# Output projection of a decoder layer: third and fourth weight slab taken tile by tile, with the norms beside later products

## What was changed

The products are taken in another order, `seq`: slabs 0 and 1 over all nine tiles as before; then slab 2 and after it slab 3 over tiles 0 to 2; then, for each of tiles 3 to 8, slab 2 and slab 3 one after the other. A tile is complete behind its product (3, t). Three tables say behind which product a tile's transposes (`turn`, TensorE), its norm (`divide`, VectorE) and its modulation (`modulate`, VectorE) are issued. GpSimd splits the FFN's first slab (`first + 4`) when product (2, 8) is done, ahead of the subtraction for tile 6; before, it did so when the 27 products of the first three slabs were done, ahead of all the subtractions. What the engines compute is the same.

```diff
--- before.py
+++ after.py
@@ -2436,7 +2436,15 @@
     nc, A, ps = K.nc, K.A, K.ps
     first = W.span["out"][0]
     shift, scale = K.modT[:, 2, :, :], K.modT[:, 3, :, :]
-    LAST = 3 * 9
+    seq = [(s, t) for s in range(2) for t in range(9)] + [(s, t) for s in (2, 3) for t in range(3)]
+    seq += [(s, t) for t in range(3, 9) for s in (2, 3)]
+    upto = {x: i + 1 for i, x in enumerate(seq)}
+    turn_behind = {(3, 2): (0,), (2, 3): (1,)}
+    turn_behind.update({(3, t + 1): (t,) for t in range(2, 7)})
+    moved_behind = {(3, 3): (0,), (3, 4): (1, 2)}
+    moved_behind.update({(3, t): (t - 2,) for t in range(5, 9)})
+    divided_behind = {(3, 1): 0, (3, 2): 1}
+    divided_behind.update({(2, t): t - 1 for t in range(3, 9)})
     with ExitStack() as ctx:
         def sb(name, shape, dt=F32):
             return ctx.enter_context(nc.sbuf_tensor(name, shape, dt))
@@ -2469,8 +2477,11 @@
 
         @block.gpsimd
         def _(pool):
-            W.split_stage(pool, "out", lambda i: (gemm, 9 * (i + 1)))
+            for s in range(1, 4):
+                W.split_slab(pool, first + s, (gemm, upto[s - 2, 8]) if s >= 2 else None)
             for t in range(TT):
+                if t == 6:
+                    W.split_slab(pool, first + 4, (gemm, upto[2, 8]))
                 cols = token_cols(t)
                 pool.wait_ge(h_hi_done, t + 1)
                 nc.gpsimd.tensor_tensor(lo[:, :, cols], merged[:, :, cols], hi[:, :, cols].bitcast(F32),
@@ -2484,7 +2495,7 @@
 
             def square(t):
                 r = rows_of(t)
-                act.wait_ge(added, LAST + t + 1)
+                act.wait_ge(added, upto[3, t])
                 if t:
                     act.wait_ge(squared, t)
                 nc.scalar.activation(sq[0:r, :], x[0:r, t, :], ACT.Square,
@@ -2521,20 +2532,20 @@
                                                  xn[:, t % 2, P * k:P * k + P], K.ident[:])
                     mm.then_inc(turned, 1)
 
-            for s in range(4):
+            for u, (s, t) in enumerate(seq):
                 wh, wl = W.pair(first + s)
-                pe.wait_ge(W.split, first + s + 1)
-                for t in range(9):
-                    u, cols = 9 * s + t, token_cols(t)
-                    if s == 0:
-                        pe.wait_ge(split, t + 1)
-                    if u >= 4:
-                        pe.wait_ge(part_done, u - 3)
-                    product(nc, ps[0:rows_of(t), u % 4, 0:256], [(hi[:, k, cols], lo[:, k, cols], wh[:, k, :], wl[:, k, :])
-                                                                 for k in range(KB)]).then_inc(gemm, 1)
-                    if s == 3 and t >= 3:
-                        turn(t - 3)
-            for t in range(6, 9):
+                if t == 0:
+                    pe.wait_ge(W.split, first + s + 1)
+                cols = token_cols(t)
+                if s == 0:
+                    pe.wait_ge(split, t + 1)
+                if u >= 4:
+                    pe.wait_ge(part_done, u - 3)
+                product(nc, ps[0:rows_of(t), u % 4, 0:256], [(hi[:, k, cols], lo[:, k, cols], wh[:, k, :], wl[:, k, :])
+                                                             for k in range(KB)]).then_inc(gemm, 1)
+                for m in turn_behind.get((s, t), ()):
+                    turn(m)
+            for t in range(7, 9):
                 turn(t)
 
         @block.vector
@@ -2572,25 +2583,21 @@
             rest(1)
             dve.wait_ge(gate_in, 32)
             dve.wait_ge(x_in, 16 * 9)
-            for s in range(4):
-                for t in range(9):
-                    r, u = rows_of(t), 9 * s + t
-                    cols = slice(256 * s, 256 * s + 256)
-                    if s == 0 and t + 2 < 9:
-                        rest(t + 2)
-                    dve.wait_ge(gemm, u + 1)
-                    v.tensor_tensor(part[0:r, u % 2, :], ps[0:r, u % 4, 0:256], gate[0:r, t // TT, cols], ALU.mult)\
-                        .then_inc(part_done, 1)
-                    dve.wait_ge(part_done, u + 1)
-                    v.tensor_tensor(x[0:r, t, cols], x[0:r, t, cols], part[0:r, u % 2, :], ALU.add).then_inc(added, 1)
-                    if s == 3:
-                        if t >= 1:
-                            divide(t - 1)
-                        if t >= 4:
-                            modulate(t - 4)
+            for u, (s, t) in enumerate(seq):
+                r, cols = rows_of(t), slice(256 * s, 256 * s + 256)
+                if s == 0 and t + 2 < 9:
+                    rest(t + 2)
+                dve.wait_ge(gemm, u + 1)
+                v.tensor_tensor(part[0:r, u % 2, :], ps[0:r, u % 4, 0:256], gate[0:r, t // TT, cols], ALU.mult)\
+                    .then_inc(part_done, 1)
+                dve.wait_ge(part_done, u + 1)
+                v.tensor_tensor(x[0:r, t, cols], x[0:r, t, cols], part[0:r, u % 2, :], ALU.add).then_inc(added, 1)
+                if (s, t) in divided_behind:
+                    divide(divided_behind[s, t])
+                for m in moved_behind.get((s, t), ()):
+                    modulate(m)
             divide(TT)
-            for t in range(5, TT):
-                modulate(t)
+            modulate(7)
             cols = slice(SEQ, NT)
             dve.wait_ge(turned, 2 * TT + 1)
             v.tensor_tensor(hs[:], ps[:, 4, 0:64].rearrange("p (k s) -> p k s", k=KB), scale[:, :, 1:9], ALU.mult).then_inc(extra, 1)
```

## What the kernel has to compute

```python
D_MODEL, SEQ, DEC_BATCH, DEC_SEQ = 1024, 1024, 8, 1
def rmsnorm(x, g):
    xf = x.astype(jnp.float32)
    y = xf * lax.rsqrt(jnp.mean(xf * xf, axis=-1, keepdims=True) + NORM_EPS)
    return (y * g.astype(jnp.float32)).astype(x.dtype)
...
    merged = (jax.nn.sigmoid(gs) * (y_ssm @ p['w_proj_ssm'])
              + jax.nn.sigmoid(ga) * (y_attn @ p['w_proj_attn']))
    x = x + g1 * (merged @ p['w_out'])
    h2 = rmsnorm(x, p['norm2_g']) * (1 + sc2) + sh2
    gate, up = jnp.split(h2 @ p['w_ffn_in'], 2, axis=-1)
    x = x + g2 * ((jax.nn.silu(gate) * up) @ p['w_ffn_out'])
```

## Where the time went without the edit

| | us |
|---|---|
| median of 3 runs | 2975.42 (2974.03 to 2977.69) |
| the profiled execution, its own time | 2976.01 |
| its span in the trace | 2974.3 |
| TensorE busy (PE) | 2755.2 (93%) |
| VectorE busy (DVE) | 1540.4 (52%) |
| ScalarE busy (ACT) | 680.6 (23%) |
| GpSimd busy (POOL) | 810.6 (27%) |

### One profiled run, no edit

How to read it: one execution, slowest core, us unless ns; L and a number is a source line. 1 busy time by engine, 2 the same in 40 slices (tenths; PEclk the granted TensorE clock), 3 DMA queues, 4 the chain that set the end, 5 groups by cost and what they waited for, 6 DMA issues and landing times. The chain is left out here.

```text
span 2974.3 us, 40645 instructions
## 1 busy us (share of the span) xinstructions
PE 2755.2 (93%) x16375; PEld 2343.0 (79%) x16375; DVE 1540.4 (52%) x2733; ACT 680.6 (23%) x1432; POOL 810.6 (27%) x486
## 2 busy tenths in 40 slices
PE   7999999998996678999979979998889999999997
PEld 4888556666785468999966669998878989898986
DVE  3313399905553357666459953554634242525155
ACT  3121211105774211221247731101210000000001
POOL 0000530004321124434326642231232222232220
PEclk9999999997998679999989989999989999999999
DMA  6110234520002144334156644333111111111111
GB/s 220 50 54 22 68 121 151 170 74 9 2 2 100 56 127 149 130 120 140 57 146 198 183 148 131 113 100 108 29 44 52 49 43 43 43 44 46 54 29 57
DMA packets 288663, 258.63 MB, mean 87 GB/s; under 512 B 21273, under 2 KB 265361, under 8 KB 288290
## 3 DMA queue, kind: packets, MB, share of 16 engines
q1 hardware_dynamic: 254780, 190.35, 21.3%
q10 hardware_dynamic: 26176, 56.16, 5.2%
q0 software_dynamic: 7520, 9.51, 1.0%
HBM read 191.04 MB, written 65.06 MB: 86 GB/s over the span
## 5 line engine op out<-in xcount | busy, mean ns | idle before, releaser
L2283 PE MATMUL ps<-h_lo,w_hi 128*128 128x344 f32 x1504 | 483.2, 321 | 18.0 <-DVE h_lo L2402 11.2
L2284 PE MATMUL ps<-h_hi,w_hi 128*128 128x344 f32 x1504 | 482.0, 321 | 0.0
L2285 PE MATMUL ps<-h_hi,w_lo 128*128 128x344 f32 x1504 | 481.9, 320 | 0.0
L2265 POOL CAST w_hi<-ring 128x2048 fp32r<-128x2048 f32 (+1 forms) x50 | 96.9, 1938 | 812.8 <-PE ps L2285 784.8
L2283 PEld LDWEIGHTS ps<-h_lo,w_hi 128*128 128x128 f32 x1504 | 284.5, 189 | 19.1 <-issue 18.4
L2285 PEld LDWEIGHTS ps<-h_hi,w_lo 128*128 128x128 f32 x1504 | 284.5, 189 | 0.0
L2284 PEld LDWEIGHTS ps<-h_hi,w_hi 128*128 128x128 f32 x1504 | 284.2, 189 | 0.2
L2283 PE MATMUL ps<-s_h_lo,s_w_hi 128*128 128x344 f32 x816 | 266.0, 326 | 0.0
L2284 PE MATMUL ps<-s_h_hi,s_w_hi 128*128 128x344 f32 x816 | 261.1, 320 | 0.0
L2285 PE MATMUL ps<-s_h_hi,s_w_lo 128*128 128x344 f32 x816 | 261.0, 320 | 0.0
L477 PE MATMUL ps<-ring,hT 128*128 128x256 f32 (+3 forms) x1152 | 237.5, 368 | 5.9 <-PEq L129 5.9
(11 more groups left out here) (416 smaller groups left out, 5213.2 us busy)
## 6 DMA issues: line engine op xcount, KB each, us to landing
ring<-in_w_ada SPq DMA_DIRECT2D x24, 1024.0 KB, 7.6
ring<-in_w_in SPq DMA_DIRECT2D x23, 1024.0 KB, 5.5
ring<-in_w_ffn_in SPq DMA_DIRECT2D x44, 512.0 KB, 4.8
ring<-in_w_in SPq DMA_DIRECT2D x24, 512.0 KB, 8.4
s_post<-post ACTq DMA_DIRECT2D x24, 512.0 KB, 2.6
post_chunk<-s_post SPq DMA_DIRECT2D x32, 384.0 KB, 3.6
ring<-in_w_ffn_out SPq DMA_DIRECT2D x10, 1024.0 KB, 5.0
s_sig<-sig ACTq DMA_DIRECT2D x16, 516.0 KB, 6.8
```

Source lines behind the costliest of these rows:

```text
L2265: self.nc.gpsimd.tensor_copy(hi, raw).then_inc(self.hi_done, 1)
L2283: nc.tensor.matmul(out, ah, bl, start=(i == 0), stop=False)
L2284: nc.tensor.matmul(out, ah, bh, start=False, stop=False)
L2285: mm = nc.tensor.matmul(out, al, bh, start=False, stop=(i == len(terms) - 1))
```

## A guess before measuring

Bounds: TensorE in the output projection, then VectorE's chain of norm, transposed copy and modulation. The last product stays near 2153, the shorter tail starts the FFN at 2168.9, 7.2 us sooner: 2968.2 us, range 2963.0 to 2973.0.

## Timing with the edit

The edit hardly moved the run time (-0.16%).

| | us |
|---|---|
| before, 20 runs | median 2975.82 |
| after, 20 runs | median 2970.85 (2967.85 to 2976.0) |
| ratio after to before | 0.9984, 95% interval 0.9978 to 0.9991 |

The change makes the kernel 0.16% faster, 4.8 us by the ratio; the forecast was 2968.2, 7.2 us faster.

The account below looks back on a forecast made before the run.

Parts of the forecast that it names:

- The tail: Behind the output projection's last product: two fewer modulations, with their GpSimd halves, are left; the FFN starts 7.2 us sooner.
- The split of the FFN's first slab: On GpSimd, moved from 2114.7 to about 2151.8; VectorE's last add waits for it, to 2158.7.
- The end of the products: In the output projection on TensorE: the last product ends near 2153, where it ended before.
- the two new waits of TensorE: Transposes of tiles 2 and 3 wait for a modulation VectorE begins only after the product just ahead, 2.35 us each.
- VectorE's add of a slab-2 product: In each pair of products it meets GpSimd's h_lo: 2.40 us instead of about 0.43, costing about 2.2 more.
- The chances: For the whole kernel: 0.60 faster by over 0.2%, 0.35 within 0.2%, 0.05 slower.
- The FFN's slow start: At the FFN's first products: the slow-clock start was left unchanged.
- The way to a slower kernel: Six pairs each lose one more 2.40 us hold to GpSimd on VectorE's path: 14.4 against 7.2, so 2982.6 us.

## Looking back

### Why the prediction was right in its direction and its gain too large

**The main cause.** The kernel is faster because the tiles are complete sooner, so that the norms run beside the products of two slabs and not of one. ScalarE squares tile 0 at 2099.55, 12.25 us behind product 18, the last of the first two slabs; before it did so at 2121.71, 32.55 behind. The stretch from product 18 to the FFN's first product falls from 86.93 to 82.31 us; the 4.62 agree with the measured ratio of 0.9984 (0.9978 to 0.9991), which is 4.8 us of 2975.82. Nearly all of it is idle time of TensorE, 19.37 us of the stretch instead of 23.55. With the new order alone, the norms left where the old kernel has them and GpSimd's split of the FFN's first slab still at the end, that stretch took 83.42 and the kernel 0.9988 of before (0.9979 to 0.9997). So the order gives 3.51 of the 4.62. That the places of the norms give the other 1.11 is not shown: one execution each lies behind it, and the two intervals overlap.

**The tail: right.** The prediction saw the gain in the stretch behind the last product: 7.2 us, down to 15.9. Measured: 23.06 to 16.25, 6.81 less.

**The split of the FFN's first slab: right.** It was forecast that this split, moved to the end, would hold VectorE's last add until it is done. The add took 4.28 us, and 0.41 with the split cut to 16 columns and the rest of the slab left out; the tail was then 11.22 instead of 16.25. So the move gives 5.03 us of the gain away. The Trainium skill, "SBUF — State Buffer", section "SBUF: two separate sides", says that VectorE and GpSimd share one pair of ports that is locked for a whole instruction and not divided, and that a VectorE instruction with two SBUF inputs contends for it with a GpSimd instruction that reads SBUF. This case agrees: the add of two SBUF operands ended 0.28 us behind GpSimd's instruction, and a multiplication with one operand in PSUM, the memory of TensorE's products, took 0.41 beside the same instruction.

**The end of the products: the step that failed.** The prediction had the last product where it was before, 63.9 us behind product 18. It ended at 66.06. The term that was mis-sized is the price of the two new waits of TensorE, whose transposes wait for VectorE's modulation (the scale and shift of an earlier tile). The waits themselves were forecast at 2.35 us and measured 2.34 and 2.35. But every product behind them was counted at 2.84 us, and the products behind the waits ran at a mean granted clock of 0.78. Product, transposes and wait took 7.77 and 7.81 us, against 3.72 for product and transposes alone: 4.69 for the waits and 3.45 on top. With GpSimd's split cut to 16 columns, product and transposes behind a wait of 2.35 kept the full clock and took 6.26 with it, so about 3.1 of the 3.45 are the clock. The trace of before held both cases. TensorE waited there for a modulation three times, 2.13, 2.14 and 2.15 us, and the clock held behind the first two and fell behind the third, which is seen from the end of each wait to the end of the next, the last to the end of the products (length first; the third number from the right is the granted clock as a share of 2.4 GHz):

```profile
2135.49:2141.55 6.06, 3.92 (x32) 3.74 (x33) 5.69 (x11) 2.75 (x7) 2.40 (x1) 1.00 0.01 3
2141.55:2147.60 6.05, 3.90 (x32) 3.73 (x33) 5.68 (x11) 2.75 (x7) 2.40 (x1) 1.00 0.00 0
2147.60:2153.03 5.43, 5.42 (x32) 3.86 (x32) 5.01 (x9) 2.75 (x7) 2.37 (x1) 0.69 0.00 0
```

Another term erred the other way. The prediction let VectorE's add of a slab-2 product meet GpSimd's subtraction in every pair of products, at 2.40 us, and allowed 2.2 us for it. Only three of six met one, for 1.05 to 1.47, and TensorE, busy 60.83 of the 66.06 us, sat idle for 0.54 beside the two waits. That this offset about half of what the clock cost is luck. The net of 2.2 us is most of the 2.6 between the 7.2 forecast for the stage and the 4.62 measured.

**The chances.** A gain of over 0.2% was given 0.60 and a change within 0.2% was given 0.35. The measured 0.16% (0.09 to 0.22) is the second, though its interval reaches into the first.

**That these waits cost time, and how much of it can be had back.** With VectorE's modulations of tiles 0 and 1 issued one product earlier both waits were gone and the products took 62.45 us instead of 66.06, the whole kernel 2966.44. That is 3.61 of the 8.14 that the two waits and their slow products cost. The rest stayed, as VectorE then kept TensorE waiting once for 2.67 us, for the norm of tile 3, with half-rate products behind it. So the prediction's wait was no pure loss: a part of it is VectorE's own pace, put in another place.

**The FFN's slow start: not quite unchanged.** The prediction left it as it was. The FFN's first chunk, from its first product to its first SiLU, took 10.53 us before and 9.32 after, by a mean granted clock of 0.72 and 0.82:

```profile
2176.09:2186.62 10.53, 10.53 (x50) 10.53 (x51) 0.00 (x0) 1.25 (x2) 6.42 (x2) 0.72 0.56 180
```

and after:

```profile
2169.61:2178.93 9.32, 9.32 (x50) 9.32 (x51) 0.00 (x0) 1.25 (x1) 6.46 (x2) 0.82 0.52 158
```

These 1.2 us are of one execution each. In the three other kernels the chunk took 9.40 (modulations earlier) and 9.90 (split cut), with TensorE idle for 4.2 us just ahead as after the change, and 10.32 with the old places of the norms, where it sat idle for 6.83 as before. So the chunk was shorter behind the shorter wait; why the clock came back sooner stays open.

**The way to a slower kernel: it did not come.** It wanted one more hold of 2.40 us by GpSimd on VectorE's path in each of six pairs of products. The adds took 1.05 to 1.47 in the three pairs where GpSimd was at work, and beside the two waits for a modulation TensorE sat idle for 0.54 in all.

### What to carry to other kernels

When a per-tile chain on other engines follows a product, an order in which tiles complete early lets it run beside the products that are left; read the gain from the stretch behind the last product, and the cost from the products' own end. Where such a chain is laid behind a product, look for a wait of TensorE on a step that begins only when that same product has ended: here it cost the wait and, where the clock fell, up to three quarters of it again in slower products, and issuing the step one product earlier gave back 3.61 us. A weight split on GpSimd that is moved to the end of a stage can be paid for by VectorE's instructions beside it: 5.03 us here.

### What the runs showed of the hardware that was not expected

Waits of TensorE of only 2.15 to 2.67 us, in the middle of a stretch at full clock, were followed by products at the lower clock, two matmuls starting about 0.21 us apart instead of 0.12. These are two matmuls of the changed kernel in the product behind its first wait, and two later in the same product:

```profile
2116.18 0.41 PE L2283 MATMUL ps<-w_lo,h_hi 128*128 128x256 f32 x1
2116.39 0.41 PE L2284 MATMUL ps<-w_hi,h_hi 128*128 128x256 f32 x1
...
2119.02 0.28 PE L2284 MATMUL ps<-w_hi,h_hi 128*128 128x256 f32 x1
2119.14 0.28 PE L2285 MATMUL ps<-w_hi,h_lo 128*128 128x256 f32 x1
```

It happened behind five of the eight waits between 2.13 and 2.67 us that lie among these products in the five traces: both of the changed kernel, the one with the modulations earlier, the second of two with the small split, and the third of three, 2.15 us, in the kernel before. The clock stayed at 1.00 behind the first two of before, 2.13 and 2.14 us, and behind the first with the small split, 2.35 us. There wait, transposes and product took 6.26 us, against 7.77 in the changed kernel with its wait of 2.34, which does the same up to that point. So the length of such a wait does not settle its price, which differs by about 1.5 us.
